# The router of a two-layer trunk on one core: tokens held still, lists read from PSUM, sums reordered, zeroing in float32r

**Profiler page.** The page is one execution under the profiler, slowest core; times in us unless marked ns, Lnnn a source line. Parts: engine busy times, 40 slices in busy tenths (PEclk is TensorE's granted clock), DMA queues, the critical chain, the costliest instruction groups (busy, mean ns, idle before and its releaser), DMA issues.

```text
span 1324.4 us, 22580 instructions
## 1 busy us (share of the span) xinstructions
PE 1217.3 (92%) x8884; PEld 955.1 (72%) x8885; DVE 650.9 (49%) x1298; ACT 452.2 (34%) x603; POOL 566.2 (43%) x261
## 2 busy tenths in 40 slices
PE   3899999989998999889969999999999799999983
PEld 1898998989976555445539989999999575555541
DVE  1285888462147233222352859892447643333235
ACT  1534334356523212121234442434664232222111
POOL 3697877688930000000035979768888000000000
PEclk8899999999999999999989999999999799999998
DMA  9877675757559899999937567745463779999992
GB/s 349 284 277 255 226 281 194 253 191 249 207 197 408 318 419 424 422 423 419 405 125 258 200 234 270 248 148 176 178 223 108 303 317 414 418 416 423 425 420 97
DMA packets 113829, 384.12 MB, mean 290 GB/s; under 512 B 4512, under 2 KB 4896, under 8 KB 104544
## 3 DMA queue, kind: packets, MB, share of 16 engines
q1 hardware_dynamic: 111776, 371.88, 73.0%
q0 software_dynamic: 1984, 11.27, 2.3%
HBM read 382.09 MB, written 1.05 MB: 289 GB/s over the span
## 4 chain that ended last, share of the span: by engine, by line
PE 76%; DMA 12%; DVE 8%; ACT 2%; issue 1%; SPq 1%; DVEq 0%; ACTq 0%
PE bank L1437 39%; PE bank L1648 14%; DMA ring<-in_w 9%; PE bank L1672 7%; PE bank L1434 6%; PE bank L1410 3%; PE bank L1625 2%; PE bank L1608 2%; DVE bank L889 2%; DMA ring<-in_w_ada 2%; ACT shared L776 1%; DVE stats L944 1%; DVE x_tok L942 1%; PE bank L1660 1%; DMA ring<-in_w_in 1%
## 5 line engine op out<-in xcount | busy, mean ns | idle before, releaser
L519 POOL TENSOR_TENSOR w_lo<-ring,w_hi 128x1024 fp32r<-128x1024 f32 x224 | 549.7, 2488 | 436.5 <-ACT w_hi L656 419.1
L656 ACT ACTIVATE w_hi<-ring 128x1024 fp32r<-128x1024 f32 x224 | 227.5, 1053 | 348.6 <-PE bank L1437 136.2
L1437 PE MATMUL bank<-u_hi,w_hi 128*128 128x256 f32 x1152 | 332.8, 289 | 8.1 <-DVE u_lo L977 3.6
L1437 PE MATMUL bank<-u_hi,w_lo 128*128 128x256 f32 x1152 | 329.1, 286 | 0.0
L1437 PE MATMUL bank<-u_lo,w_hi 128*128 128x256 f32 x1152 | 329.1, 286 | 0.0
L1648 PE MATMUL bank<-ring,shared 128*64 128x256 f32 x2240 | 250.2, 380 | 13.3 <-DMA ring<-in_w 13.3
L1648 PEld LDWEIGHTS bank<-ring,shared 128*64 128x64 f32 x2240 | 160.8, 137 | 111.4 <-DMA ring<-in_w 23.3
L1437 PEld LDWEIGHTS bank<-u_hi,w_hi 128*128 128x128 f32 x1152 | 224.3, 195 | 16.3 <-issue 5.5
L1437 PEld LDWEIGHTS bank<-u_lo,w_hi 128*128 128x128 f32 x1152 | 224.4, 195 | 0.6 <-issue 0.5
L1437 PEld LDWEIGHTS bank<-u_hi,w_lo 128*128 128x128 f32 x1152 | 224.2, 195 | 0.0
L889 DVE SCALAR_TENSOR_TENSOR bank<-shared,chan_sb,bank 128x256 f32<-128x256 f32 x464 | 183.7, 480 | 0.4
(11 more groups left out here) (224 smaller groups left out, 1480.2 us busy)
## 6 DMA issues: line engine op xcount, KB each, us to landing
ring<-in_w SPq DMA_DIRECT2D x96, 2048.0 KB, 18.2
ring<-in_w_in SPq DMA_DIRECT2D x28, 2048.0 KB, 11.0
ring<-in_w_ada SPq DMA_DIRECT2D x24, 2048.0 KB, 8.2
ring<-in_w_gate SPq DMA_DIRECT2D x12, 2048.0 KB, 8.6
ring<-in_w_branch SPq DMA_DIRECT2D x12, 2048.0 KB, 8.1
ring<-in_w_o SPq DMA_DIRECT2D x4, 2048.0 KB, 7.9
shared<-in_rows POOLq DMA_DIRECT2D x3, 1024.0 KB, 5.0
row_buf<-in_rows POOLq DMA_DIRECT2D x3, 1024.0 KB, 7.0
```

The costliest lines, as they stand in the source:

```text
L519: nc.gpsimd.tensor_tensor(w_lo[:, u % RAW, chunk(c), :], w_raw(u)[:, chunk(c), :], w_hi[:, m % 2, chunk(c), :], ALU.subtract).then_inc(w_l ...
L656: nc.scalar.activation(w_hi[:, m % 2, chunk(c), :], w_raw(u)[:, chunk(c), :], ACT.Copy).then_inc(w_hi_ready, 1)
L1437: ins = mm(banks[i][:, j * T:(j + 1) * T], w[:, k, at_m * P:(at_m + 1) * P], a[:, k, :], **flags)
```

**Starting point.**

| | value |
|---|---|
| median of the timed runs | 1326.06 us |
| profiled execution: its own time | 1326.19 us |
| its span | 1324.4 us |
| busy: TensorE, VectorE, ScalarE, GpSimd | 92%, 49%, 34%, 43% |
| chain that ended last: TensorE, DMA, VectorE | 76%, 12%, 8% |
| the chain's share that is the wait for an expert's matrix | 9% |
| router of layer 0: start of the first logits product to start of the gather | 401.34 to 416.62 us |
| router of layer 1: the same | 1048.86 to 1065.20 us |
| VectorE, lower half of the second 128 tokens (L1176), layer 0 | 1.22 us from 404.48 |
| ScalarE, exponential (L751), layer 0 | 0.23 us from 404.59 |
| VectorE, first sum over the exponentials (L1204), layer 0 | from 405.61 |
| VectorE, mask of chosen experts (L1233), layer 0 | 0.19 us from 409.84 |

**Computes.**

```python
logits = jnp.einsum('td,de->te', xt, w_router)          # 256 tokens x 16 experts
scores = jax.nn.softmax(logits, axis=-1)
sel = (scores + b_router).reshape(n_tok, N_GROUPS, EXPERTS_PER_GROUP)
group_score = jnp.sum(lax.top_k(sel, TOP_K)[0], axis=-1)
g_idx = jnp.argmax(group_score, axis=-1)
sel_in = jnp.take_along_axis(sel, g_idx[:, None, None], axis=1)[:, 0]
_, loc = lax.top_k(sel_in, TOP_K)
eid = g_idx[:, None] * EXPERTS_PER_GROUP + loc
gate = jnp.take_along_axis(scores, eid, axis=1)
gate = gate / jnp.sum(gate, axis=-1, keepdims=True)
...
order = jnp.argsort(e_flat)                              # assignments sorted by expert
...
h = jax.nn.silu(xb @ w1[e]) * (xb @ w3[e])               # per block of an expert's tokens
out = h @ w2[e]
```

**Change tried.** The logits are made by one group of 16 products with `u_ch` (128 channels x 128 tokens) as the stationary operand and the 16 columns of the router's matrix as the moving one, begun as each bank of `turn2` is drained; the transposes of the first 128 tokens are done before the second are normalised. VectorE reads logits, ranks and counts from PSUM in place of copies; the lower half of the second 128 tokens is made ahead of the logits; the score is scaled and biased in one operation for each 128 tokens; the step of one that was added and taken away is gone. All four banks are zeroed by float32r products ahead of the ranks, and the second conditioning sum comes behind the ranks. The gather runs over the first 128 tokens before the second and waits for each one's list by itself.

```diff
@@ -149,8 +149,8 @@
             who = "act" if what == "gate" or (what == "in" and n in by_act) else "dve"
             uses += [((what, n, i), who) for i in range(2)]
     uses += [(("turn2", i), "act" if i % 2 == 0 else "dve") for i in range(KD // 2)]
-    uses += [(("partial", 0), "dve"), (("logits", 0), "dve")]
-    uses += [(("sum", n), "act") for n in LATE] + [(("ranks", 0), "dve")] + [(("ada", n), "dve") for n in LATE]
+    uses += [(("logits", 0), "dve")]
+    uses += [(("sum", LATE[0]), "act"), (("ranks", 0), "dve"), (("sum", LATE[1]), "act")] + [(("ada", n), "dve") for n in LATE]
     uses += [(("gather", half, b), "act") for half in range(2) for b in range(KD // 2)]
     return uses
 
...
@@ -576,6 +576,7 @@
                 nc.gpsimd.memset(turned, 0.0).then_inc(moe_zeroed, 1)
                 nc.gpsimd.memset(sorted_ch[:, :, SLOTS:SORTED], 0.0).then_inc(moe_zeroed, 1)
                 nc.gpsimd.memset(pick, 0.0).then_inc(moe_zeroed, 1)
+                nc.gpsimd.memset(picked[:].bitcast(F32), 0.0).then_inc(moe_zeroed, 1)
                 if l < DEPTH - 1:
                     continue
                 pool.wait_ge(x_step, 2 * TT * (l + 1))
@@ -747,7 +748,7 @@
                     act.wait_ge(ln1_done, TT * l + t + 1)
                     nc.scalar.activation(x_hi[:, t, :], x_tok[:, t, :], ACT.Copy).then_inc(x_hi_ready, 1)
                 turn(l, "turn2", 0, SHIFT2, SCALE2)
-                act.wait_ge(max_ready, l + 1)
+                after_drain(act, l, ("logits", 0))
                 nc.scalar.activation(r_small[:, 1], r_small[:, 0], ACT.Exp).then_inc(exp_ready, 1)
                 for n in LATE:
                     copy_sum(l, n)
@@ -762,7 +763,7 @@
                                                        ACT.Identity, bias=mod[:, SHIFT2, k:k + 1], scale=mod[:, SCALE2, k:k + 1])
                         ins.then_inc(drained["act"], 1)
                 act.wait_ge(blocks_ready, l + 1)
-                act.wait_ge(moe_zeroed, 4 * (l + 1))
+                act.wait_ge(moe_zeroed, 5 * (l + 1))
 
                 def expert(pair, q):
                     e = 2 * pair + q
@@ -1177,6 +1178,7 @@
 
                 rows_lower(0)
                 turn(l, "turn2", SHIFT2, SCALE2, (1, 3))
+                rows_lower(1)
 
 
                 def small(i):
@@ -1188,23 +1190,20 @@
                 def over(ap, dim, shape):
                     return ap.unsqueeze(dim).broadcast_to(shape)
 
-                LOG, EXP, SCORE, SEL, CHOSEN, CS, MASK, MS, G, PREF, DST, POS, W0 = range(13)
-                partial = r_wide[:, 0]
+                LOG, EXP, SPARE, SEL, CHOSEN, CS, MASK, MS, G, PREF, DST, POS, W0 = range(13)
                 dve.wait_ge(params_in, 16 * 3)
-                filled(dve, l, ("partial", 0))
-                drain(v.tensor_copy(partial, bank(l, ("partial", 0))[:, 0:T]))
                 filled(dve, l, ("logits", 0))
-                drain(v.tensor_copy(small(LOG), bank(l, ("logits", 0))[:, 0:TT * EXPERTS].rearrange("p (n e) -> p n e", n=TT)))
-                after_drain(dve, l, ("logits", 0))
+                logits = bank(l, ("logits", 0))[:, 0:TT * EXPERTS].rearrange("p (n e) -> p n e", n=TT)
                 red = r_small[:, W0]
-                then(l, v.tensor_reduce(red[:, 0, 0:TT], small(LOG), AX_X, ALU.max))
-                v.tensor_tensor(small(LOG), small(LOG), over(red[:, 0, 0:TT], 2, [P, TT, EXPERTS]), ALU.subtract).then_inc(max_ready, 1)
-                rows_lower(1)
+                then(l, v.tensor_reduce(red[:, 0, 0:TT], logits, AX_X, ALU.max))
+                drain(v.tensor_tensor(small(LOG), logits, over(red[:, 0, 0:TT], 2, [P, TT, EXPERTS]), ALU.subtract))
                 dve.wait_ge(exp_ready, l + 1)
                 then(l, v.tensor_reduce(red[:, 0, 2:2 + TT], small(EXP), AX_X, ALU.add))
                 then(l, v.reciprocal(red[:, 0, 4:4 + TT], red[:, 0, 2:2 + TT]))
-                then(l, v.tensor_tensor(small(SCORE), small(EXP), over(red[:, 0, 4:4 + TT], 2, [P, TT, EXPERTS]), ALU.mult))
-                then(l, v.tensor_tensor(small(SEL), small(SCORE), brout_sb[:].unsqueeze(1).broadcast_to([P, TT, EXPERTS]), ALU.add))
+                for t in range(TT):
+                    ins = v.scalar_tensor_tensor(out=small(SEL)[:, t], in0=small(EXP)[:, t], scalar=red[:, 0, 4 + t:5 + t], in1=brout_sb[:],
+                                                 op0=ALU.mult, op1=ALU.add)
+                then(l, ins)
                 dve.wait_ge(moe_consts_in, 32 * (l + 1))
 
                 def beaten(src, rows_n, out_ap, gt, eq):
@@ -1233,29 +1232,27 @@
                 v.tensor_tensor(groups(small(MASK)), groups(small(CHOSEN)),
                                 grank.unsqueeze(2).broadcast_to([P, TT * GROUPS, PER_GROUP]), ALU.mult).then_inc(mask_ready, 1)
                 dve.wait_ge(mask_ready, l + 1)
-                then(l, v.tensor_tensor(small(MS), small(MASK), small(SCORE), ALU.mult))
+                then(l, v.tensor_tensor(small(MS), small(MASK), small(EXP), ALU.mult))
                 then(l, v.tensor_reduce(red[:, 0, 6:6 + TT], small(MS), AX_X, ALU.add))
                 then(l, v.reciprocal(red[:, 0, 8:8 + TT], red[:, 0, 6:6 + TT]))
                 then(l, v.tensor_tensor(small(G), small(MS), over(red[:, 0, 8:8 + TT], 2, [P, TT, EXPERTS]), ALU.mult))
 
                 filled(dve, l, ("ranks", 0))
                 rk = bank(l, ("ranks", 0))
+                ranks = rk[:, 0:TT * EXPERTS].rearrange("p (n e) -> p n e", n=TT)
+                totals = rk[:, TT * EXPERTS:(TT + 1) * EXPERTS]
                 count = r_small[:, W0 + 2, 0]
-                v.tensor_copy(small(PREF), rk[:, 0:TT * EXPERTS].rearrange("p (n e) -> p n e", n=TT))
-                drain(v.tensor_copy(count, rk[:, TT * EXPERTS:(TT + 1) * EXPERTS]))
-                after_drain(dve, l, ("ranks", 0))
                 start = r_small[:, W0 + 2, 1]
                 s16 = r_wide[:, 2].rearrange("p (a b) -> p a b", a=EXPERTS)
-                then(l, v.tensor_tensor(s16, tri16, count.unsqueeze(1).broadcast_to([P, EXPERTS, EXPERTS]), ALU.mult))
+                then(l, v.tensor_tensor(s16, tri16, totals.unsqueeze(1).broadcast_to([P, EXPERTS, EXPERTS]), ALU.mult))
                 then(l, v.tensor_reduce(start, s16, AX_X, ALU.add))
 
-                then(l, v.tensor_tensor(small(DST), small(PREF), start.unsqueeze(1).broadcast_to([P, TT, EXPERTS]), ALU.add))
+                then(l, v.tensor_tensor(small(DST), ranks, start.unsqueeze(1).broadcast_to([P, TT, EXPERTS]), ALU.add))
                 lo, hi = small(W0 + 3), small(W0 + 4)
                 v.scalar_tensor_tensor(out=lo, in0=small(DST), scalar=-BIG, in1=small(MASK), op0=ALU.add, op1=ALU.mult)
-                then(l, v.scalar_tensor_tensor(out=hi, in0=small(DST), scalar=1.0, in1=small(MASK), op0=ALU.add, op1=ALU.mult))
+                then(l, v.tensor_tensor(hi, small(DST), small(MASK), ALU.mult))
                 v.tensor_reduce(red[:, 0, 10:10 + TT], lo, AX_X, ALU.min)
                 then(l, v.tensor_reduce(red[:, 0, 12:12 + TT], hi, AX_X, ALU.max))
-                then(l, v.tensor_scalar(red[:, 0, 12:12 + TT], red[:, 0, 12:12 + TT], -1.0, None, ALU.add))
                 for t in range(TT):
                     ins = v.tensor_scalar(onehot[:, t, :], iota, red[:, 0, 10 + t:11 + t], BIG, ALU.subtract, ALU.is_equal)
                 then(l, ins)
@@ -1263,9 +1260,11 @@
                     v.scalar_tensor_tensor(out=onehot[:, t, :], in0=iota, scalar=red[:, 0, 12 + t:13 + t], in1=onehot[:, t, :],
                                            op0=ALU.is_equal, op1=ALU.add).then_inc(onehot_ready, 1)
 
+                v.tensor_copy(small(PREF), ranks)
+                drain(v.tensor_copy(count, totals))
+                after_drain(dve, l, ("ranks", 0))
                 for n in LATE:
                     ada_out(l, n)
-                after_drain(dve, l, ("ada", LATE[0]))
                 nb = r_small[:, W0 + 5, 0]
                 then(l, v.tensor_scalar(nb, count, float(BLOCK), 1.0, ALU.is_gt, ALU.add))
                 for i in range(2, T // BLOCK):
@@ -1293,8 +1292,7 @@
                             dve.wait_ge(x_step, 2 * TT * l + t + 1)
                         v.tensor_tensor(x_tok[:, t, :], x_tok[:, t, :], row_buf[:, row, :],
                                         (ALU.mult, ALU.add)[row]).then_inc(x_step, 1)
-                v.memset(picked[:].bitcast(F32), 0.0)
-                dve.wait_ge(moe_zeroed, 4 * (l + 1))
+                dve.wait_ge(moe_zeroed, 5 * (l + 1))
 
                 def split_y(b, hi_count):
 
@@ -1440,18 +1438,16 @@
                     if c < CHUNKS - 1:
                         ins.then_inc(w_read, 1)
 
-            def turn(l, name):
-                for i in range(KD // 2):
-                    ps = open_bank(l, (name, i))
-                    for j in range(2):
-                        k = 2 * i + j
-                        for t in range(TT):
-                            part_x = strided(x_tok[:, t, :], k)
```

(67 more changed lines are left out.)

**Predicted.** The prediction took the router's chain of waits up to the gather, where nothing overlaps, as the bound, with an earlier gather passed on whole. Savings of 2.8 + 1.8 = 4.6 us gave 1321.5 us, range 1316.5 to 1325.5.

**Outcome.** New time over old: 0.9957, so close to no change.

The changed kernel takes 1320.02 us (median of five runs, 1318.1 to 1322.03) against 1326.06 us before: a ratio of 0.9957, 95% interval 0.9943 to 0.9972, so 6.0 us less with an interval of about 4 to 8. The profiled execution took 1318.1 us with a span of 1316.4 us, 1.9 us under the median; single executions of one kernel differ by some microseconds here, and where a profile is 8.0 us shorter than the other, not all of that is the change.

What follows compares the result with a forecast made beforehand.

Steps and rivals of the forecast that it cites:

- its two halves: Gather start in the two routers: 2.8 us earlier in layer 0, about 1.8 us saved in layer 1.
- That an earlier gather reaches the end: Weight transfers run out of free slots during the gather, so an earlier gather passes on whole to the layer's end.
- The stretch behind the logits: Layer 0, logits to gather: mask near 409.0 instead of 410.0, ranks end 410.1 instead of 411.9, TensorE done about 413.8.
- The logits in layer 0: Layer 0's router: 32 pieces of about 0.11 us at full clock, 3.6 us, ending where the old ones do, near 403.9.
- The way to the other side that the prediction gave: Thin logits products lower or hold down the clock until the gather in both layers: about 1331 us; slower given 0.08.
- The other part of it: Half clock also in the moved sum and ada products behind the ranks: about 3.5 us more in each layer.
- The logits in layer 1: Layer 1's router: clock at 0.50, 0.23 us a piece, some 7.2 us, ending about 1.0 us later than before.
- the sum of 4.6 us: Both routers together: 2.8 us saved in layer 0 plus 1.8 us in layer 1, giving 1321.5 us.

Runs made afterwards that it cites:

- the forty-product kernel: Changed kernel with 40 more products of zeros in each layer between the last ada product and the gather: 1329.23 us, ratio 1.0059 to the kernel before.

**Why the prediction was right in its sum and wrong in its two halves.**

**The main cause.** The kernel became 6.0 us faster (1326.06 to 1320.02 us) because in each of the two layers the gather starts 2.3 to 2.5 us earlier behind the end of the router's logits: 12.7 us before, 10.3 to 10.4 us after, in four of four layers traced. That accounts for 4.8 us. About 1.4 us a layer of it lie ahead of the ranks (their start moved from 6.8 to 5.4 us behind the logits) and about 1.0 us between ranks and gather (6.0 to 4.9 or 5.0 us). It takes both halves of the change, because at each of the two points two queues end nearly level. Ahead of the ranks these are TensorE's (sums and zeroing) and VectorE's (the chain to the mask of chosen experts): before, TensorE reached the ranks 6.8 us behind the logits, and the mask was ready at 6.15. At the gather they are TensorE's sum and ada products and VectorE's one-hot lists: before, the gather waited 1.25 us for the lists; after, the first list was ready 0.15 us before TensorE came to it in layer 0. With only TensorE's order and zeroing put back the gather started 11.7 to 11.8 us behind the logits and the kernel took 1321.6 us; with only VectorE's chain put back it started at 12.5 and 14.1 us and the kernel took 1322.4 us. So VectorE's shorter chain alone, with the lists handed over one by one, is worth 0.9 to 1.0 us a layer; TensorE's order alone, with the same handing over, gave 0.3 us in one layer and cost 1.4 us in the other (the clock fell behind the mask in both, for longer in the second); both together are worth 2.4 us. These prices come from the traces; in the timed runs the two variants lie 3 and 4 us above the changed kernel, each with about 3 us either way.

**That an earlier gather reaches the end: right.** The prediction said the weight transfers stall for free slots during the gather, so nothing of the router is hidden. Eighty more products ahead of the gather in each layer, 19.2 us in all, made the kernel 19.6 us slower than the changed one on the same chip, with some 2 us either way. That the free slots are the reason was not tested by itself; the rate of the transfers over the gather's end and the first expert, 262 GB/s after and 255 before, fits it.

**The stretch behind the logits: right, a little too hopeful.** The prediction said that the ranks would wait for VectorE's mask, 5.1 us behind the logits, and the gather for TensorE's moved sum and ada products, 3.7 us. The mask came after 5.2 us, the sum and the ada products took 3.8 us, and the gather started 10.3 us behind the logits instead of the 9.9 forecast. Of the 0.4 us the most is the way from the mask to the end of the ranks, put at 1.1 us and measured at 1.4. One step held only in part: in layer 1 of this trace TensorE's sum and zeroing, put at 3 to 4.4 us, took 5.6 us at half clock and ended 0.4 us behind the mask; at full clock, in another trace, they took 3.0 us.

**The logits in layer 0: the mis-sized term.** The prediction had 32 pieces at 0.11 us, 3.6 us, ending where the old ones did. They took 4.95 us. The granted clock fell to 0.50 at 401.0, 2.3 us into them, while TensorE was busy without a gap; the logits ended 9.81 us behind the statistics instead of 8.46. So layer 0 gained 1.1 us and not the 2.8 forecast. In a second trace of the same kernel the clock stayed at 1.00, the logits took 3.73 us, and layer 0 gained 2.3 us. The way to the other side that the prediction gave, a clock that falls in the thin products, is real, then, but it costs 1.2 us in the logits of this trace, and it comes and goes from execution to execution: in four of the six traces with the new logits the clock fell inside them in layer 0 (0.7 to 1.7 us more than 8.58), in two it did not. The other part of it, half clock in the moved sum and the ada products as well, was seen only with VectorE's chain put back and in one layer of the kernel with eighty more products, where the sum took 3.5 us instead of 1.85. The forecast time of that other side was also added up wrong: three terms of 3.5 us on 1321.5 give 1332 us, not 1331.

**The logits in layer 1: wrong in sign.** The prediction took the half clock of the trace before as given, 7.2 us for the logits and their end 1.0 us later. They took 4.24 us at a clock of 1.00 for three of them and ended 1.3 us earlier, and the layer gained 3.65 us and not 1.8. This was no merit of the new product: with the old two products put back in the changed kernel the logits of layer 1 ended 9.61 us behind the statistics, against 9.18 to 9.74 with the new one, and 10.89 in the trace before. The trace before had caught a long stretch of half clock, from 1042 to 1055 us. A term of the sum was built on the clock of a single execution. The two errors cancelled, -1.7 us in one layer and +1.85 in the other: that the sum of 4.6 us came so near the 4.8 us traced is luck.

**What the new logits are worth.** By the traces nothing: in layer 0, with the new ones at full clock, 8.58 us from the statistics to their end, and with the old 8.46 and 8.63, the last 0.5 and 0.9 us of these at half clock. The kernel with the old logits and the rest of the change took 1319.9 us, ratio 0.9968 against 0.9957 and 0.9958 with the new ones, intervals that overlap; a gain of 1 to 2 us would not show in them.

**What stays open.** Of the 6.0 us measured, 4.8 lie in the router's stretches of the two traces; the remainder is within what single executions differ by. How much of TensorE's half is the float32r zeroing and how much the sum moved behind the ranks was not taken apart, nor was the gather that waits for each list by itself. For the last the changed kernel's trace gives an estimate: in layer 0 the second list was ready 0.7 us behind the first, at 414.5 us, so a gather that waited for both would start about 0.6 us later than 413.95.

How much TensorE's half is worth also hangs on the clock, and no run holds it still. In the kernel before, about 2.9 us of the way to the ranks ran at half clock in each layer. By the sum's 1.85 us at full clock, twice, and 1.92 us of zeroing, TensorE would otherwise have been done about 5.6 us behind the logits (an estimate), ahead of the mask at 6.15, and VectorE's chain would have been the one to shorten first.

**What to carry to other kernels.**

Where a point waits for two queues that end within a microsecond of each other, shortening one alone gives only the difference between them; find the second from the trace before the first is touched, at both clocks if the engine's clock moves there, and move work behind the meeting point rather than only making it faster. A cost read from one profile at half clock is a cost of that execution: take a second profile, or give the term both prices, before it goes into a sum. If it matters whether a delay reaches the end, put a known amount of dummy work there and see what comes out.

**What the runs showed of the hardware.**

Round the two routers the granted clock reads 0.50 or 1.00 in most windows of 1 us, with values between only where it changes, and where it falls differs between executions of the same instructions. In layer 0 of the changed kernel it fell during the logits at 401.0 us in one execution and only 1.0 us behind their end, at 402.0, in another; in the forty-product kernel, the same up to there, it did not fall at all. The Trainium skill, page "TensorE: Matmul & The Clock Gate", section "What's actually happening", gives these two levels as the states and says that in three measured kernels no ratio between them occurred. It also says that the same kernel measured 6, 11 or 14 slow products, depending on where the activity monitor stood at the kernel's start. The traces here agree that it varies from run to run, with 8.58 to 10.29 us for one and the same stretch, LayerNorm statistics to the end of the logits in layer 0, in the six that hold it.

The clock can fall while TensorE is recorded as busy. Two windows of the changed kernel, layer 0, inside the logits, the second reaching 0.3 us into the sum behind them:

```profile
399.00:401.00 2.00, 2.00 (x20) 2.00 (x19) 1.83 (x3) 1.79 (x3) 0.00 (x0) 1.00 0.98 418
401.00:404.00 3.00, 3.00 (x17) 2.76 (x21) 0.19 (x1) 0.00 (x0) 0.00 (x0) 0.50 1.00 426
```

TensorE counts as busy for all 5 us and the clock halves at 401.0 all the same. What ran just before were these products of 16 moving columns, a gap of 0.5 us, transposes of 128 columns and products of one column. Which of these brings the fall, these runs do not say. A wait does not always bring it: in layer 0 of the forty-product kernel TensorE waited 2.37 us for the mask and the clock stayed at 1.00, while with VectorE's chain put back it waited 1.5 us there and the clock fell during the ranks.
